# Prompt attention: queries of two heads in one transpose, and the plain queries read from the projection's rows

**Profile.** The page is one execution under the profiler, slowest core; times in us unless marked ns, Lnnn a source line. Parts: engine busy times, 40 slices in busy tenths (PEclk is TensorE's granted clock), DMA queues, the critical chain, the costliest instruction groups (busy, mean ns, idle before and its releaser), DMA issues. The chain is left out here.

```text
span 1926.2 us, 26505 instructions
## 1 busy us (share of the span) xinstructions
PE 1765.7 (92%) x9676; PEld 1525.3 (79%) x9676; DVE 1032.1 (54%) x1899; ACT 844.9 (44%) x1712; POOL 219.4 (11%) x369
## 2 busy tenths in 40 slices
PE   7997869788999987899799989999999999999997
PEld 5996846576777866778588869899989999899996
DVE  5533647567788865564534345444455544644344
ACT  5311424366677756321555434333344443433333
POOL 0001431143333321021000000000000000000000
PEclk9998879879999978999899989999999999999999
DMA  6722343100000006130131103333344343433331
GB/s 225 206 96 69 110 142 106 36 1 1 1 1 2 1 6 231 55 130 1 66 132 44 44 31 124 131 132 131 131 151 145 135 171 132 157 132 131 129 116 49
DMA packets 110625, 184.54 MB, mean 96 GB/s; under 512 B 19141, under 2 KB 79509, under 8 KB 110448
## 3 DMA queue, kind: packets, MB, share of 16 engines
q1 hardware_dynamic: 100584, 163.47, 25.1%
q0 software_dynamic: 6096, 18.46, 3.0%
q10 hardware_dynamic: 3840, 1.23, 0.3%
HBM read 174.64 MB, written 12.73 MB: 97 GB/s over the span
## 5 line engine op out<-in xcount | busy, mean ns | idle before, releaser
L3080 DVE TENSOR_TENSOR mlp_dn_lo<-top_w_out_raw,mlp_dn_hi 128x1024 fp32r<-128x1024 f32 x96 | 117.6, 1225 | 299.8 <-ACT mlp_dn_hi L2984 299.8
L2896 PE MATMUL mlp_psU<-mlp_xT_hi,mlp_up_hi 128*128 128x384 f32 (+1 forms) x768 | 253.1, 330 | 6.7 <-DVE mlp_up_lo L3074 6.7
L2896 PE MATMUL mlp_psU<-mlp_xT_hi,mlp_up_lo 128*128 128x384 f32 (+1 forms) x768 | 252.0, 328 | 0.0
L2896 PE MATMUL mlp_psU<-mlp_xT_lo,mlp_up_hi 128*128 128x384 f32 (+1 forms) x768 | 251.7, 328 | 0.0
L2984 ACT CAST mlp_dn_hi<-top_w_out_raw 128x1024 fp32r<-128x1024 f32 x96 | 100.6, 1048 | 270.4 <-PE mlp_acc L2918 186.7
L2918 PE MATMUL mlp_acc<-mlp_dn_lo,mlp_h_hi 128*128 128x512 f32 x512 | 200.7, 392 | 0.0
L2918 PE MATMUL mlp_acc<-mlp_dn_hi,mlp_h_lo 128*128 128x512 f32 x512 | 200.5, 392 | 0.0
L2918 PE MATMUL mlp_acc<-mlp_dn_hi,mlp_h_hi 128*128 128x512 f32 x512 | 199.4, 389 | 0.0
L2896 PEld LDWEIGHTS mlp_psU<-mlp_xT_hi,mlp_up_hi 128*128 128x128 f32 x768 | 145.2, 189 | 10.8 <-issue 5.9
L2896 PEld LDWEIGHTS mlp_psU<-mlp_xT_lo,mlp_up_hi 128*128 128x128 f32 x768 | 145.1, 189 | 3.1
L2896 PEld LDWEIGHTS mlp_psU<-mlp_xT_hi,mlp_up_lo 128*128 128x128 f32 x768 | 145.0, 189 | 0.0
(11 more groups left out here) (426 smaller groups left out, 3921.2 us busy)
## 6 DMA issues: line engine op xcount, KB each, us to landing
top_w_out_raw<-in_w_up SPq DMA_DIRECT2D x48, 1024.0 KB
top_w_out_raw<-in_w_down SPq DMA_DIRECT2D x48, 1024.0 KB
top_shared<-in_cache_mem_kv SPq DMA_DIRECT2D x8, 1024.0 KB, 5.0
qkv_w_raw<-in_w_in SPq DMA_DIRECT2D x8, 652.0 KB, 5.4
qkv_w_raw<-in_w_mkv SPq DMA_DIRECT2D x8, 512.0 KB, 6.3
qkv_x_t<-in_x_prompt POOLq DMA_DIRECT2D x8, 512.0 KB, 4.8
cmpin_raw<-in_cache_cmp_kv SPq DMA_DIRECT2D x32, 128.0 KB, 3.0
smp_sel<-in_cache_sel_kv SPq DMA_DIRECT2D x32, 128.0 KB
```

Source lines behind the costliest of these rows:

```text
L2896: m = nc.tensor.matmul(psU[n % 2][:, 0:w], a[:, u % 2, c, :], b[:, g % 2, c, 0:w], start=(c == 0 and n_pass == 0), stop=(c == KC - 1 and n ...
L3080: nc.vector.tensor_tensor(dn_lo[:, u % 2], dn_raw[:, k, a, :], dn_hi[:, u % 2].bitcast(F32), ALU.subtract).then_inc(s_dl, 1)
```

**Starting point.**

- median of 3 runs: 1921.71 us (1919.39 to 1922.5)
- profiled execution, its own time: 1928.2 us
- its span in the trace: 1926.2 us
- mean granted TensorE clock: 0.949
- TensorE busy: 1765.7 us, 92%
- VectorE busy: 1032.1 us, 54%
- ScalarE busy: 844.9 us, 44%
- GpSimd busy: 219.4 us, 11%

**Task.**

```python
def nsa_attention(q, qr, gates, pos_base, cmp_full, sel_blk, win_ext, win_pos0, p):
    ...
        qc = grp(lax.dynamic_slice_in_dim(q, q0, qb, 1))
        qs = grp(lax.dynamic_slice_in_dim(qr, q0, qb, 1))
        ...
        s = jnp.einsum('bqghd,bngd->bqghn', qc, ck) * SCALE
        ...
        s = jnp.einsum('bqghd,bqgkld->bqghkl', qs, kv_s[..., 0, :]) * SCALE
        ...
        s = jnp.einsum('bqghd,bkgd->bqghk', qs, kw[:, :, 0]) * SCALE
        ...
        o = g[..., 0:1] * o_c + g[..., 1:2] * o_s + g[..., 2:3] * o_w
```

**Modification.** Two heads that lie side by side in a row are transposed together, so that the even head lands in partitions 0 to 63 of the bank and the odd one in 64 to 127. The plain queries are taken from the projection's rows `yq` directly, and GpSimd writes only the rotated ones, once, to `q_whole`. A tile has two query steps in place of four, one for each key group, with 4 transposes, two ScalarE and two VectorE operations on 64 partitions each; one pair of operations is for the even heads and one for the odd ones, and it writes across partitions where the half differs.

```diff
-        for s in range(3):
+        for s in range(2):
             yield "prep", (order[0], s)
...
-                prep = [(i, 3), (i, 4)] if g == 0 else [(k, s) for k in after for s in range(0 if k else 1, 3)]
+                prep = [(i, 2)] if g == 0 else [(k, s) for k in after for s in range(0 if k else 1, 2)]
...
+        def queries(s, e, part):
+
+            return qS[part * HD:(part + 1) * HD, s - 1, e].rearrange("p v k t -> p (v k) t")
...
-                    nc.gpsimd.tensor_copy(q_dup[:, 0], q.broadcast_to([P, NH, 2, HD]))
-                    nc.gpsimd.tensor_copy(q_dup[:, 1, :, :, ROT:HD], q[:, :, :, ROT:HD].broadcast_to([P, NH, 2, HD - ROT]))
-                    nc.gpsimd.tensor_copy(q_dup[:, 1, :, :, 0:ROT], r).then_inc(s_qd, 1)
+                    q = yq[:, i, C_Q:C_Q + AW].rearrange("p (h d) -> p h d", d=HD)
+                    nc.gpsimd.tensor_copy(q_whole[:, :, ROT:HD], q[:, :, ROT:HD])
+                    nc.gpsimd.tensor_copy(q_whole[:, :, 0:ROT], q_rot[:, i]).then_inc(s_qd, 1)
...
                         for x in range(4):
-                            src = k_dup[:, x // 2, x % 2] if s == 0 else q_dup[:, (s - 1) % 2, 4 * ((s - 1) // 2) + x]
-                            m = nc.tensor.transpose(bank[kind, arg][:, x, :], src.rearrange("p a b -> p (a b)"), ident[:, :])
+                            h = HPG * (s - 1) + 2 * (x % 2)
+                            if s == 0:
+                                src = k_dup[:, x // 2, x % 2].rearrange("p a b -> p (a b)")
+                            elif x < 2:
+                                src = yq[:, i, C_Q + h * HD:C_Q + (h + 2) * HD]
+                            else:
+                                src = q_whole[:, h:h + 2, :].rearrange("p a b -> p (a b)")
+                            m = nc.tensor.transpose(bank[kind, arg][:, x, :], src, ident[:, :])
...
-                            dst = qS[:, (s - 1) % 2, 4 * ((s - 1) // 2):4 * ((s - 1) // 2) + 4, :]
-                            nc.scalar.mul(dst, bank[kind, arg][:, :, :], SCALE).then_inc(s_qh, 1)
+                            for e in range(2):
+                                src = bank[kind, arg][e * HD:(e + 1) * HD]
+                                nc.scalar.mul(queries(s, e, 0), src, SCALE).then_inc(s_qh, 1)
...
-                            q = qS[HD:P, (s - 1) % 2, 4 * ((s - 1) // 2):4 * ((s - 1) // 2) + 4, :]
-                            nc.vector.scalar_tensor_tensor(q, bank[kind, arg][HD:P, :, :], SCALE, q.bitcast(F32), ALU.mult,
-                                                           ALU.subtract).then_inc(s_ql, 1)
+                            for e in range(2):
+                                dve.wait_ge(s_qh, prep_hi(arg) + e + 1)
+                                src = bank[kind, arg][e * HD:(e + 1) * HD]
+                                last = nc.vector.scalar_tensor_tensor(queries(s, e, 1), src, SCALE, queries(s, e, 0).bitcast(F32),
+                                                                      ALU.mult, ALU.subtract)
+                            last.then_inc(s_ql, 1)
```

More of the change, by code:

```diff
@@ L1635, in prompt_attention @@
         gate = ph.sb("gate", [P, n_tiles, NH, 3])
-        q_dup = ph.sb("q_dup", [P, 2, NH, 2, HD])
+        q_whole = ph.sb("q_whole", [P, NH, HD])
         k_dup = ph.sb("k_dup", [P, 2, NG, 2, HD])
-        qS = ph.sb("qS", [P, 2, NH, P], F32R)
+        qS = ph.sb("qS", [P, NG, 2, 2, HPG // 2, P], F32R)
         k_hi = ph.sb("k_hi", [P, 2, NG, SEQ], F32R)
@@ L1689, in prompt_attention, with prep_hi @@
         prep_no = preps.index
+        def prep_hi(arg):
+            return sum(1 if s == 0 else 2 for _, s in preps[:prep_no(arg)])
+        def queries(s, e, part):
+            return qS[part * HD:(part + 1) * HD, s - 1, e].rearrange("p v k t -> p (v k) t")
         def free_heads(room, k, n):
@@ L1717, in double_keys, with rotated_queries @@
                     m.then_inc(s_kd, 1)
-                def double_queries(i):
+                def rotated_queries(i):
                     if i != order[0]:
-                        pool.wait_ge(s_qt, prep_no((order[order.index(i) - 1], 4)) + 1)
-                    q = yq[:, i, C_Q:C_Q + AW].rearrange("p (h d) -> p h d", d=HD).unsqueeze(2)
-                    r = q_rot[:, i].unsqueeze(2).broadcast_to([P, NH, 2, ROT])
-                    nc.gpsimd.tensor_copy(q_dup[:, 0], q.broadcast_to([P, NH, 2, HD]))
-                    nc.gpsimd.tensor_copy(q_dup[:, 1, :, :, ROT:HD], q[:, :, :, ROT:HD].broadcast_to([P, NH, 2, HD - ROT]))
-                    nc.gpsimd.tensor_copy(q_dup[:, 1, :, :, 0:ROT], r).then_inc(s_qd, 1)
+                        pool.wait_ge(s_qt, prep_no((order[order.index(i) - 1], 2)) + 1)
+                    q = yq[:, i, C_Q:C_Q + AW].rearrange("p (h d) -> p h d", d=HD)
+                    nc.gpsimd.tensor_copy(q_whole[:, :, ROT:HD], q[:, :, ROT:HD])
+                    nc.gpsimd.tensor_copy(q_whole[:, :, 0:ROT], q_rot[:, i]).then_inc(s_qd, 1)
                 double_keys(0)
-                double_queries(order[0])
+                rotated_queries(order[0])
                 double_keys(order[0])
@@ L1733, in _ @@
                         double_keys(arg[0] + 1)
-                    if kind == "prep" and arg[1] == 4 and arg[0]:
-                        double_queries(order[order.index(arg[0]) + 1])
+                    if kind == "prep" and arg[1] == 2 and arg[0]:
+                        rotated_queries(order[order.index(arg[0]) + 1])
                     if kind == "scale":
@@ L1787, in _ @@
                         n = HPG * u + hh
-                        h = HPG * g + hh
                         nsel, _ = cols_of(i)
-                        pe.wait_ge(s_ql, prep_no((i, 2 if g == 0 else 4)) + 1)
+                        pe.wait_ge(s_ql, prep_no((i, 1 if g == 0 else 2)) + 1)
                         a0, room, *_ = places(i, n)
@@ L1793, in _ @@
                             pe.wait_ge(s_ea, free_heads(room, 1, n))
-                        q = qS[:, 1, h, :]
+                        q = qS[:, g, hh % 2, 1, hh // 2, :]
                         for c in range(0, nsel, 512):
@@ L1818, in _ @@
                         out = flatB[:, b1:b1 + NCH]
-                        qc = qS[:, 0, h, :]
+                        qc = qS[:, g, hh % 2, 0, hh // 2, :]
                         nc.tensor.matmul(out, qc, ck_hi[:, g, :], start=True, stop=False)
@@ L1909, in _ @@
                         i, s = arg
-                        p = prep_no(arg)
-                        dve.wait_ge(s_qh, p + 1)
                         if s == 0:
+                            dve.wait_ge(s_qh, prep_hi(arg) + 1)
                             dve.wait_ge(s_vh, i + 1)
```

**After the run.** The kernel now needs 0.54% more time.

| | before | after |
|---|---|---|
| median, in runs beside each other | 1922.11 us (4 runs, 1919.39 to 1925.94) | 1935.45 us (4 runs, 1928.65 to 1938.23) |
| ratio, 95% interval | | 1.0054 (1.0031 to 1.0078) |
| profiled execution, its own time | 1928.2 us | 1928.65 us |
| first scores of the stage to its end | 331.9 us | 336.5 us |
| of that at the lower granted clock | 58.8 us | 66.0 us |

The stage ends with TensorE's last product. The granted clock of TensorE has two levels in the traces, 1.0 and 0.5; the second is the lower clock of the table.

The account below looks back on a forecast made before the run. The prediction took TensorE to bound the stage. From 1921.7 us it took off 11.6 us for halved transposes and added 5 us for longer-held banks, giving 1915.5 us, with a range from 1910.5 to 1922 us.

Parts of the forecast that it names:

- TensorE was taken as what bounds the stage: Stage from 384 to 712 us: TensorE busy 297 of 328 us, so its work counts; waits make up the other tenth.
- 64 transposes as worth 11.6 us: Query transposes on TensorE: halving 128 to 64 was to remove some 11.6 of their 23.3 us busy time.
- Busy time was read as a measure of load: Stage's engines: TensorE's 297 busy us were set against 254 us of VectorE and 220 us of ScalarE.
- The sum: Whole kernel: 11.6 us less and 5 us more, some 6 us under 1921.7 us.
- The merged steps were charged 0.3 us each: Query steps: longer bank hold and a later window exponential were to cost 0.3 us a step, 5 us in all.
- the other path that the prediction named in half a sentence: Window scores: the second ScalarE operation also pushes back the exponential TensorE waits for, 7.1 us already; no separate size.
- the operations of VectorE and ScalarE would last as long with half the partitions: Query steps: 32 operations remain on each engine, 593 and 695 ns each, so neither engine loses work.
- The way to the other side: 16 query steps: doubled hold fully exposed, 20.6 us less 11.6 us, about 1931 us; slower by over 0.2% had chance 0.10.

**Why the prediction was wrong.**

The main cause that the runs show is ScalarE's second operation in a merged query step. Before, a query step had one ScalarE operation, and it fitted into a wait ahead of the exponential of a head's window scores. The change puts two of them into that place, for the even and for the odd heads, and the second overlaps neither of its neighbours, so that the pair takes 1.22 us. Leaving the second one out of 14 of the 16 merged steps brought the kernel from 1935.5 us to 1922.3 us, the time of the kernel before. Only a part of these 13 us is lost to it directly. At the same mean granted clock of TensorE the changed kernel is some 4 us slower than before, and leaving the operation out is worth between 5 and 6 us. The rest of the loss, some 7 us in the means, goes with a lower mean clock, 0.947 against 0.955, and what lowers that clock stays open.

*TensorE was taken as what bounds the stage, from 297 busy us of 328, and 64 transposes as worth 11.6 us.* This step failed. The kernel before with 62 transposes left out took 1926.6 us, no less than the 1922.6 us beside it; set against runs at the same clock (0.951 against 0.957 beside it) it is some 2 us faster. In five units (a unit is four heads of one tile) at full clock the kernel before took 117.9 us and the one with half of the transposes 117.8 us. What sets a head's period is a ring of VectorE and ScalarE: selection exponential, window exponential, high parts of the probabilities, their remainders, the next maximum, the next selection exponential. Ahead of the window exponential the ring runs through VectorE's window maximum, with 0.18 us to spare on ScalarE, as long as no query operation stands there. At 1024 keys and with no query step a head takes 6.01 us, in the kernel before and in the changed one. TensorE works close beside that ring, busy for most of the time without setting the period; the transposes were worth about a fifth of what was counted.

*Busy time was read as a measure of load.* The Trainium skill says in "Perfetto Trace Analysis", section "Identifying the Most-Contended Engine", that matmul busy share is not a good measure of how close TensorE is to its roofline, and that MFU (the share of its peak rate) and the busy share of weight loads should be used instead. By weight loads the order changes here: from 580 to 630 us in the kernel before, matmuls were busy for 46.8 of 50 us, weight loads for 38.8 us and VectorE for 42.5 us, so that VectorE and not TensorE was the most loaded engine. It would have told against the 11.6 us; it would not have shown the ring, in which ScalarE at 35.7 us has its part.

*The sum had no term for the granted clock.* This failed as well: the mean clock of the changed kernel's four runs was 0.947, against 0.955 over 46 runs of the kernel before, whose time rises by 0.82 us for each 0.001 of clock lost. With that some 7 us go, more than the 6 us by which the kernel was to become faster.

*The merged steps were charged 0.3 us each, 5 us in all, mainly for holding a bank.* The size was near, the place was not. At the same clock the kernel is 4 us slower although half of the transposes are gone, which alone were worth some 2 us, so the merged steps cost about 6 us by this estimate. The wait of TensorE for the bank rose only from 1.2 to 1.6 us. The cost was in the other path that the prediction named in half a sentence, ScalarE's exponential: in a head with a merged step it started 0.62 us after the maximum that it needs, against 0.04 us before.

*That the operations of VectorE and ScalarE would last as long with half the partitions* was right: 690 against 695 ns and 589 against 593 ns. But the room that they take is another matter. Before, what follows a query operation of ScalarE at once started 0.48 us after it. Behind an operation of the odd heads, which writes to the other half of the partitions, it starts 0.62 us after it. And one operation cost nothing to speak of in the first head of a unit, since ScalarE was waiting for VectorE's maximum, while the second one held the exponential up.

*The way to the other side was put at 1931 us, by the exposed hold of all 16 steps less the saved transposes.* The time came near the measured 1935 us by luck: the transposes saved some 2 us and not 11.6, it was one ScalarE operation and not a pair on both engines whose removal gave back the loss, and some 7 us came with the clock. Leaving out a VectorE operation instead took 5 us off the median, but at the same clock nothing (3.7 against 4.0 us above the kernel before), and nothing in the six units at full clock.

*Two rivals.* A lower granted clock is not the whole cause, since 1.8 us are lost in six units at full clock and 4 us at equal mean clock; but it goes with the larger part of the measured loss. That fewer transposes bring it about is not shown: leaving them out of the kernel before lowered the mean clock from 0.957 to 0.951, but with all transposes of the changed kernel issued twice it was 0.951 as well. The new operand layout has a part of its own. With the merged steps taken apart, and transposes and layout left as they were, the kernel took 1930.8 us, at the same clock some 3 us more than the kernel before. In the first 13 units, with the same time at the lower clock, its trace is 2.4 us longer than before; 13 operations of the odd heads with 0.14 us of lost overlap make 1.8 us of that, by estimate. Merging the steps makes up the rest, some 3 us by the same estimate as above.

Also open: why the mean clock of the changed kernel is lower, and why leaving the second ScalarE operation out brought it back to 0.953. That time and clock go together is seen in runs of one kernel; that the clock makes the time, and not the other way round, no run here shows.

**What to carry to other kernels.**

Before work on an engine with a high busy share is priced, follow one period of the loop around through the engines' timelines, from an instruction to its next instance, and see which operations stand in the closed chain; work that is not in it is worth little, however busy its engine: 62 transposes with 11 us of busy time were worth some 2 us here. Two operations of equal total in one place are dearer than one each in two places when each place has slack for one: look how long the engine waits there, and for whom. Price an operation by the distance to the start of the next one and not by its duration alone. And compare runs of two kernels at the same mean granted clock as well as by their medians. Try a change of place only with both ends of the slack known, since one place further the same operations cost 8 to 25 us more here.

**What the runs showed of the hardware.**

The time at the lower granted clock differs between executions in code that is the same: behind the prompt attention the traces have 51.5 to 69.0 us of it, and runs of one kernel spread over up to 17 us (1917.08 to 1934.37 us for the kernel before, 29 runs, at mean clocks of 0.962 and 0.943). A change worth 5 us can be seen here only in medians of many runs, at equal mean clock, or in stretches at one clock.

On ScalarE an operation that reads 512 columns of partitions 64 to 127 and writes them to partitions 0 to 63 lasts as long as one that stays in its partitions, 0.59 us, but the next operation starts 0.62 us after it instead of 0.48 us. That the crossing is the reason, and not the half that is read, was not separated.
